# Difference attention: the weight unit of a group between its transposes and its values

### Which function is being tuned?

```python
def diff_attention(h, w_in, w_out, lq1, lk1, lq2, lk2, subln_g, rel_bias, layer_idx):
    q, k, v = jnp.split(h @ w_in, 3, axis=-1)
    q = q.reshape(B, S, DA_HEADS, 2, DA_QK_DIM)      # 8 heads, two maps each, 64 wide
    k = k.reshape(B, S, DA_HEADS, 2, DA_QK_DIM)
    v = v.reshape(B, S, DA_HEADS, DA_V_DIM)          # 128 wide
    ...
```

### What does the change do?

In the two difference-attention stages the call of `between(g)`, which emits the weight unit of a group, moves in the instruction streams of TensorE, VectorE and ScalarE. On TensorE it stood ahead of the wait for the group's probabilities and its transposes; it now stands behind the transposes and ahead of the wait for their copy and the values. On VectorE the copy of the unit stood ahead of the copies of the group before's output and of the transposes; it now stands behind both. On ScalarE only the counting of the PSUM banks is adapted: its unit still comes behind the next group's exponentials. The other attention stages keep their order.

```diff
-            def attention(groups, score, values, probs, pt, between=None, late=False):
+            def attention(groups, score, values, probs, pt, between=None, late=False, inner=False):
...
-                    if between is not None:
+                    if between is not None and not inner:
                         between(g)
...
                         ins.then_inc(turned, 1)
+                    if inner:
+                        between(g)
                     pe.wait_ge(turned_in, c.next(turned_in, spec["nk"] // P))
                     values(g, pt)
...
-                attention(groups_diff(), score, values, prob2, pt2, between)
+                attention(groups_diff(), score, values, prob2, pt2, between, inner=True)
...
-            def exps(groups, probs, scale, sink=None, between=None, late=False):
+            def exps(groups, probs, scale, sink=None, between=None, late=False, inner=False):
...
                     if g + 1 < len(groups) and not late:
                         exp(g + 1)
+                    if inner:
+                        gbank[0] += spec["nk"] // P
+                        between(g)
+                        gbank[0] += spec.get("outs", 1)
+                        continue
...
-                exps(groups_diff(), prob2, 1.0, between=between)
+                exps(groups_diff(), prob2, 1.0, between=between, inner=True)
...
-                          between=None, late=False):
+                          between=None, late=False, inner=False):
...
-                    if between is not None:
+                    if between is not None and not inner:
                         between(g)
                     if g + 1 < len(groups) and late:
                         peak(g + 1)
                     if not late:
                         output_copies(g - 1, outs)
                     turned_copies(g)
+                    if inner:
+                        between(g)
...
-                          between=between)
+                          between=between, inner=True)
```

### What does the profiler show before the change?

The page is one execution under the profiler, slowest core; times in us unless marked ns, Lnnn a source line. Parts: engine busy times, 40 slices in busy tenths (PEclk is TensorE's granted clock), DMA queues, the critical chain, the costliest instruction groups (busy, mean ns, idle before and its releaser), DMA issues.

```text
span 3228.2 us, 56050 instructions
## 1 busy us (share of the span) xinstructions
PE 3049.0 (94%) x24256; PEld 2971.6 (92%) x24256; DVE 1236.1 (38%) x1901; ACT 1326.3 (41%) x1368; POOL 2126.4 (66%) x464
## 2 busy tenths in 40 slices
PE   7999899999998999989999987999999999889998
PEld 7999889999998899978899987899998999879998
DVE  3226433233264343274331268333134431563431
ACT  4344534343344344434433551444354433334432
POOL 6876458778764587745587770548776588636585
PEclk9999889999998899999999999999999999989999
DMA  6543335545542355533355540335554354424353
GB/s 219 193 176 144 131 120 181 183 177 183 184 156 108 128 186 180 184 117 121 130 181 183 177 150 1 118 118 183 183 183 144 133 183 180 157 92 157 133 182 116
DMA packets 73441, 496.85 MB, mean 154 GB/s; under 512 B 8027, under 2 KB 12763, under 8 KB 14084
## 3 DMA queue, kind: packets, MB, share of 16 engines
q1 hardware_dynamic: 67768, 485.85, 42.0%
q10 hardware_dynamic: 5452, 7.62, 1.0%
HBM read 490.01 MB, written 3.41 MB: 153 GB/s over the span
## 4 chain that ended last, share of the span: by engine, by line
PE 81%; DVE 9%; DMA 3%; issue 3%; ACT 2%; POOL 2%; SPq 0%; DVEq 0%; POOLq 0%
PE G L408 20%; PE G L409 19%; PE G L410 19%; PE S L409 5%; PE S L410 5%; PE S L408 5%; DMA raw<-w_units 3%; PE G L618 2%; DVE al L1477 2%; POOL wl L369 2%; PE S L841 1%; ACT wh L953 1%; PE S L896 1%; DVE pt L1709 1%; PE S L629 1%
## 5 line engine op out<-in xcount | busy, mean ns | idle before, releaser
L369 POOL TENSOR_TENSOR wl<-raw,wh 128x2048 fp32r<-128x2048 f32 x460 | 2126.2, 4631 | 1070.7 <-ACT wh L953 1057.0
L953 ACT ACTIVATE wh<-raw 128x2048 fp32r<-128x2048 f32 x456 | 870.8, 1912 | 1106.9 <-DMA raw<-w_units 1106.8
L408 PE MATMUL G<-ah,wl 128*128 128x256 f32 x4368 | 1255.1, 287 | 14.9 <-DVE al L1477 6.5
L409 PE MATMUL G<-al,wh 128*128 128x256 f32 x4368 | 1247.3, 286 | 0.0
L410 PE MATMUL G<-ah,wh 128*128 128x256 f32 x4368 | 1246.7, 285 | 0.0
L408 PEld LDWEIGHTS G<-ah,wl 128*128 128x128 f32 x4368 | 849.6, 195 | 28.8 <-issue 21.2
L409 PEld LDWEIGHTS G<-al,wh 128*128 128x128 f32 x4368 | 849.7, 195 | 0.1
L410 PEld LDWEIGHTS G<-ah,wh 128*128 128x128 f32 x4368 | 849.1, 194 | 0.0
L409 PE MATMUL S<-gl,wh 128*128 128x256 f32 x1408 | 399.2, 284 | 0.0
L410 PE MATMUL S<-gh,wh 128*128 128x256 f32 x1408 | 398.5, 283 | 0.0
L408 PE MATMUL S<-gh,wl 128*128 128x256 f32 x1408 | 395.1, 281 | 0.0
(11 more groups left out here) (349 smaller groups left out, 4052.3 us busy)
## 6 DMA issues: line engine op xcount, KB each, us to landing
raw<-w_units SPq DMA_DIRECT2D x460, 1024.0 KB, 4.8
bias<-tables ACTq DMA_DIRECT2D x24, 128.0 KB, 4.1
tables<-trow ACTq DMA_DIRECT2D x1, 1536.0 KB
x<-x_in SPq DMA_DIRECT2D x4, 256.0 KB, 5.0
con<-consts SPq DMA_DIRECT2D x1, 1024.0 KB, 17.1
memx<-mem_in ACTq DMA_DIRECT2D x1, 1024.0 KB, 4.8
out<-full SPq DMA_DIRECT2D x4, 256.0 KB, 2.6
tables<-trow ACTq DMA_DIRECT2D x1, 768.0 KB
```

The source lines that it names most:

```text
L369: pool.tensor_tensor(wl[:, j * UW:(j + 1) * UW], raw[:, j * UW:(j + 1) * UW], wh[:, j * UW:(j + 1) * UW].bitcast(F32), ALU.subtract)\
L408: pe.matmul(out, sl, vh, start=start and k == 0, stop=False, **kw)
L409: pe.matmul(out, sh, vl, start=False, stop=False, **kw)
L953: act.activation(wh[:, j * UW:(j + 1) * UW], raw[:, j * UW:(j + 1) * UW], ACT.Copy)\
```

### What were the times without the change?

| what | value |
|---|---|
| median of three runs | 3223.21 us |
| profiled execution, its own time | 3229.98 us |
| profiled execution, span | 3228.2 us |
| TensorE busy | 3049.0 us, 94% |
| GpSimd busy | 2126.4 us, 66% |
| ScalarE busy | 1326.3 us, 41% |
| VectorE busy | 1236.1 us, 38% |
| share of TensorE in the chain that ended last | 81% |
| share of VectorE in that chain | 9% |
| VectorE's copy of transposed weights (line 1709) in that chain | 1% |

### What happened to the run time?

Slower: a run takes 0.77% more time than it did.

The changed kernel takes 3246.52 us, the median of four runs (3245.38 to 3251.29); the kernel before, run beside it, takes 3224.89 us (3222.62 to 3226.95). The ratio is 1.0077, with a 95% interval of 1.0065 to 1.0089: slower by 21.6 us.

What follows compares the result with a forecast made beforehand. TensorE was to be bound by a loop with VectorE, lengthened by GpSimd's subtraction: about 12 us over five groups plus some 2 us at start and tail per stage, 28 us for two stages, giving 3251 us, range 3228 to 3276.

Steps and rivals of the forecast that it cites:

- The saving: Difference-attention stages: TensorE's 1.34 us wait for VectorE's copy of transposed weights goes, seven times, at most 9 us a stage.
- The loop: Unit g+1 waits for finish g+1, which waits for unit g's copy: 12.7 or 11.2 us per group.
- the step: In the loop, the next finish meets GpSimd's running subtraction and ends about 1.2 us behind it.
- The stall: VectorE's small multiply of the finish stands still while GpSimd subtracts: 3.58 us, ending with the 4.54 us subtraction.
- Colder matmuls behind the gaps: TensorE's matmuls behind the new gaps run colder; given no size, left to the range.
- the price of a group in the kernel before: Attention loop in the old order: about 9.6 us per group, against which the new loop's loss was counted.
- the start and the end of a stage: Outside the five looped groups, only some 2 us more are lost at each stage's start and tail.

### Why was the prediction right, and where a term was off?

The main cause of the 21.6 us is a meeting of two things. In the new order VectorE finishes the next group's probabilities (normalizes and combines them) only after it has copied the unit out, and TensorE waits for that finish; and at just that moment GpSimd is in its subtraction of 4.5 us, behind which VectorE's multiply stands still. The proof is the crossing of the two: with the subtraction cut to 0.32 us in these loops (64 of 2048 columns, the rest of the low parts left out), the new order went from a ratio of 1.0077 to the kernel before to one of 0.9987 (3246.52 us, and 3218.06 us in a later run whose kernel before took 3221.45 us), while the old order only went from 3221.45 us to 3219.74 us.

What each is worth can be estimated from the runs. With the finish put ahead of the unit's copy on VectorE, which opens the loop, the new order of TensorE took 3206.33 us, 15 us less than the kernel before. With the loop closed and the subtraction short it took 3218.06 us, so the loop alone costs about 12 us, no more than the saving (an estimate, as these two kernels differ in the subtraction too). The long subtraction adds 25 us: together the 21.6 us.

Point by point:

- The forecast was 3251 us, in a range of 3228 to 3276 us, and slower with a chance of 0.82; measured were 3246.52 us.
- The saving: that the wait for the copies of the transposed weights, 1.34 us in a typical group, would go, at most 9 us a stage. It did: 10.8 us in the first stage became 0.6 us, a little more than forecast, as the first of these waits was 3.45 us. It was worth having; with the finish put ahead of the unit's copy on VectorE, it shows, and the kernel took 0.995 of the time of the kernel before (0.9933 to 0.9966).
- The loop: unit, copy, finish, transposes, then the next unit. It was forecast at 12.7 and 11.2 us in turn, as the next group has 256 or 128 keys. Measured in the first stage were 13.0, 11.1, 12.9, 11.4 and 12.9 us. That the finish ends about 1.2 us behind the subtraction was read where the stall was hidden. In the open it ended 1.2 us behind the stall for 128 keys (1412.77 to 1413.93) and 1.6 us for 256 (1425.31 to 1426.87). In one turn, that of 11.4 us, the multiply took only 0.23 us and the step failed: the unit ran at a mean granted clock of 0.68 of full speed (8.3 us, where one at 1.00 took 6.0 us), and with its copy behind it VectorE reached the multiply at 1436.88, just behind the subtraction's end at 1436.82. That this turn still came near the forecast is luck.
- The stall: that VectorE's small multiply of the finish stands still while GpSimd runs. In the changed kernel it took up to 4.15 us, and in that turn it ended at 1425.31, the subtraction at 1425.29. The Trainium skill, page SBUF — State Buffer, section "SBUF: two separate sides", describes a port pair that VectorE, for some of its operations, and GpSimd share under an exclusive lock, held for a whole instruction. The trace agrees: in the four turns of the first stage in which the multiply met the long subtraction it ended 0.02 to 0.03 us behind it, and it took 0.23 us where it met none.
- Colder matmuls behind the gaps were left to the range. They cost nothing on top: with idle matmuls, whose results nothing uses, filling the gaps, the granted clock over the loop rose from 0.86 to 0.94 and the time stayed at 1.0075 of the kernel before. The slower units lay in the shadow of the subtraction.
- The first term that was mis-sized: the price of a group in the kernel before, taken as about 9.6 us. It was the pace of the later groups; the mean of the five was 10.4 us, because the first of them took 13.96 us, with a wait of 3.45 us for the copy and a granted clock of 0.63 over the group. So the five groups lost 61.37 - 51.99 = 9.4 us in the first stage where the forecast had about 12 us, and 10.3 us in the second. These two differences come to some 4 us of the 6.4 us by which the forecast of 28 us was too high.
- The second term that was mis-sized: the start and the end of a stage, forecast as a loss of some 2 us. At the start nothing was lost: the first transposes began 10.3 us behind the first matmuls of the stage, 11.1 us before. From the sixth transposes to the last values the first stage lost 5.1 us, where one more unit than before was still to be done. From there to VectorE's first operation on the sums of the head norm it won 3.5 us back (12.54 us before, 8.99 us after); 2.6 us of it came from the 16 matmuls of those sums, which took 3.61 us at a granted clock of 1.00 instead of 6.24 us at 0.57. That makes a net loss of 1.6 us. In the second stage the same two stretches won 0.9 us, because there the kernel before had a stall in the open: its last finish met a subtraction, and TensorE waited 5.52 us for it. So the first stage came near the forecast by parts that the forecast did not have, and the second went the other way: together 0.7 us where the forecast had 4 us.

By these traces the two stages lost about 19.5 us, by the medians the program lost 21.6 us; the profiled execution of the kernel before was 5.1 us above its median, so the split of the 6.4 us among the terms is rough.

### What carries over to other kernels?

Before moving work of one engine into a gap, ask which wait the work has been covering where it stood: here it covered a softmax chain of three engines, with stalls of about 3 to 4 us in it that TensorE's waits hardly showed. Look in the stream of every other engine for what now stands behind the moved work; if the next result that someone waits for stands behind it, the move closes a loop, and the order on that engine has to be moved too. A stall that is hidden today is a price to be written down, as it comes due as soon as its cover is gone.

### What did the runs show of the hardware that was not expected?

A multiply of two elements per partition lasted 4.15 us beside GpSimd's subtraction, against 0.23 us undisturbed, while 0.2 us earlier and within the same subtraction (from 1420.79) a reciprocal of four elements took its usual 0.17 us. So not every operation of VectorE is held up, and here the small size of an operation did not save it.

Filling TensorE's gaps with idle matmuls raised the granted clock over the loop from 0.86 to 0.94 and left the time where it was; VectorE's multiplies behind the subtraction took 3.1 us more in the first stage. Slow matmuls ahead of an end that another engine sets cost nothing here.
